# A feed-forward down-projection: tokens stationary and a full product, against weights stationary and seven block products in place of eight

**Profiler page.** The page is one execution under the profiler, slowest core; times in us unless marked ns, Lnnn a source line. Parts: engine busy times, 40 slices in busy tenths (PEclk is TensorE's granted clock), DMA queues, the critical chain, the costliest instruction groups (busy, mean ns, idle before and its releaser), DMA issues.

```text
span 1612.3 us, 21536 instructions
## 1 busy us (share of the span) xinstructions
PE 1543.6 (96%) x8353; PEld 939.7 (58%) x8353; DVE 926.8 (57%) x1687; ACT 428.3 (27%) x1133; POOL 432.8 (27%) x420
## 2 busy tenths in 40 slices
PE   5999999999999979999889999999999999999998
PEld 3554455344677656666555666646777777744443
DVE  3437799999998387877667644323554545510111
ACT  2131323001111545456367444001121111100000
POOL 1100000001000576666377660200433333200000
PEclk9989998999999989999999999999999999999999
DMA  6531023026321677887877872700322222222100
GB/s 172 208 104 63 11 107 124 27 87 237 116 89 40 240 273 274 295 311 282 246 231 207 286 220 74 254 0 9 110 76 61 73 78 79 79 91 78 44 28 31
DMA packets 87938, 218.36 MB, mean 135 GB/s; under 512 B 13338, under 2 KB 37678, under 8 KB 83854
## 3 DMA queue, kind: packets, MB, share of 16 engines
q0 software_dynamic: 26864, 116.66, 21.2%
q1 hardware_dynamic: 60974, 100.33, 18.9%
HBM read 199.99 MB, written 16.84 MB: 134 GB/s over the span
## 4 chain that ended last, share of the span: by engine, by line
PE 80%; issue 8%; DVE 6%; DMA 3%; POOL 2%; ACT 2%; SPq 0%; POOLq 0%; DVEq 0%; ACTq 0%
PE PS L2271 19%; PE PS L665 13%; PE PS L2306 12%; PE PS L2203 4%; PE PS L784 4%; PE PS L1134 4%; PE PS L1068 3%; PE PS L686 2%; PE PS L1728 2%; PE PS L716 2%; PE PS L2178 2%; POOL mem L1966 2%; PE PS L1610 1%; PE PS L2809 1%; PE PS L1710 1%
## 5 line engine op out<-in xcount | busy, mean ns | idle before, releaser
L2271 PE MATMUL PS<-mem 128*128 128x296 f32 x1232 | 309.5, 412 | 0.6 <-DVE mem L2527 0.6
L2271 PEld LDWEIGHTS PS<-mem 128*128 128x128 f32 x1232 | 231.7, 189 | 75.9 <-issue 1.2
L665 PE MATMUL PS<-mem 128*128 128x512 f32 (+3 forms) x580 | 235.5, 562 | 0.0
L2306 PE MATMUL PS<-mem 128*128 128x512 f32 (+1 forms) x440 | 189.4, 592 | 0.0
L1966 POOL DMA_INDIRECT mem<-in_cache_dsa_k,mem x128 | 140.4, 1097 | 144.6 <-issue 134.7
L665 PEld LDWEIGHTS PS<-mem 128*128 128x128 f32 (+1 forms) x580 | 100.9, 187 | 120.9 <-issue 120.7
L1966 POOL DMA_INDIRECT mem<-in_cache_dsa_v,mem x128 | 124.3, 971 | 74.5 <-PE PS L1710 37.0
L2306 PEld LDWEIGHTS PS<-mem 128*128 128x128 f32 (+1 forms) x440 | 79.6, 181 | 108.9 <-issue 108.5
L716 PE MATMUL PS<-mem 128*128 128x216 f32 (+1 forms) x512 | 129.0, 412 | 0.0
L2527 DVE TENSOR_TENSOR mem<-mem,PS 128x296 f32<-128x296 f32 x88 | 40.7, 462 | 142.8 <-PE PS L2271 141.6
L716 PEld LDWEIGHTS PS<-mem 128*128 128x128 f32 x512 | 94.9, 189 | 33.8 <-ACT mem L512 0.7
(11 more groups left out here) (333 smaller groups left out, 2030.9 us busy)
## 6 DMA issues: line engine op xcount, KB each, us to landing
mem<-in_w_in SPq DMA_DIRECT2D x10, 2048.0 KB, 8.2
mem<-in_w_ffn_g SPq DMA_DIRECT2D x11, 1024.0 KB, 5.4
mem<-in_w_ffn_u SPq DMA_DIRECT2D x11, 1024.0 KB, 5.3
mem<-in_w_ffn_d SPq DMA_DIRECT2D x10, 1024.0 KB, 5.2
tmp_gates<-mem SPq DMA_DIRECT2D x16, 296.0 KB, 2.1
mem<-tmp_gates SPq DMA_DIRECT2D x16, 296.0 KB, 4.1
mem<-in_w_o SPq DMA_DIRECT2D x2, 2048.0 KB, 10.5
mem<-in_x_prompt SPq DMA_DIRECT2D x6, 512.0 KB, 12.4
```

What stands on the lines that cost most here:

```text
L665: ins = pe.matmul(PS[0:n, b[bank], out_at:out_at + width], left[:, k, cols], w[:, k, at:at + width], start=k == 0, stop=k == k_range - 1)
L2271: ins = pe.matmul(PS[:, ffn_bank(mat, i), 0:HT], left[:, k, :], right[:, k, :], start=i in (1, 5, 6) and k == 0, stop=i in (2, 3, 4) and k ...
L2306: return pe.matmul(PS[0:TW[m], (5 * n + m) % 8, :], upT[:, f, token_cols(m)], w[:, i, :], start=f == 0, stop=f == NF - 1)
```

**Old kernel.**

- median of 3 executions: 1608.37 us (1607.03 to 1612.97)
- the profiled execution: 1614.34 us, span 1612.3 us
- TensorE (PE) busy: 1543.6 us, 96% of the span
- VectorE (DVE) busy: 926.8 us, 57%
- ScalarE (ACT) busy: 428.3 us, 27%
- GpSimd (POOL) busy: 432.8 us, 27%
- mean DMA rate over the span: 135 GB/s
- granted TensorE clock, mean: 0.979
- chain that ended last: PE 80%, issue 8%, DVE 6%, DMA 3%

**Computes.**

```python
def conv_ffn(h, conv_state, lw):
    g = jnp.einsum('bld,df->blf', h, lw['w_ffn_g'])      # d = 1024, f = 2816
    u = jnp.einsum('bld,df->blf', h, lw['w_ffn_u'])
    ...                                                  # gc: causal convolution of g, width 3
    out = jnp.einsum('blf,fd->bld', jax.nn.silu(gc) * u, lw['w_ffn_d'])
    return out, gp[:, L:]

f, conv_new = conv_ffn(rms_norm(x, lw['norm2_g']), state, lw)
x = x + f
y = rms_norm(x, final_g)
```

**Patch.** The down-projection is turned round: the weights are the stationary side and 296 tokens the moving one. The outputs are taken in four quarters (`q`) of 256 columns; in each, the 2x2 blocks are the two halves of the columns, the even and odd feature blocks, and the two halves of the tokens, and seven products, each summed over 11 blocks, stand in place of eight. VectorE forms the sums of the weights (four operations of 128x1408 per quarter) and, once, those of the gated features (four of 128x3256). ScalarE copies three products of each quarter out of PSUM, and VectorE adds the others. The result has its columns on the partitions, so TensorE turns it back by transposes into token rows, ten per quarter, and VectorE adds them to `x2`. The weights of a quarter come in two DMA loads into one of two buffers. The last quarter's turn, the final norm and the stores are split: tiles 3 and 4 are finished ahead of the rest, and tiles 0 to 2 are squared and scaled in two pieces of columns, 896 and 128. The regions of memory that hold the new tiles are left out of the diff, as are lists of names.

```diff
@@ -2120,22 +2130,24 @@
...
+            for q in range(NY):
+                for j in range(2):
+                    if q == 0 and j == 0:
+                        sp.wait_ge(sem("piece_used"), upto("piece_used", pieces[-3]))
+                    elif q == 1 and j == 0:
+                        sp.wait_ge(sem("piece_used"), upto("piece_used", pieces[-1]))
+                        sp.dma_start(g_row, I["final_g"].partition_broadcast(128)).then_inc(
+                            sem("g_row_in"), tick("g_row_in", by=16))
+                    elif q >= 2 and j == 0:
+                        sp.wait_ge(sem("late_product"), upto("late_product", q - 2, 4))
+                    src = I["w_ffn_d"][0].rearrange("(p j r) n -> r j p n", j=2, r=128)[:, j, :, 256 * q:256 * q + 256]
+                    sp.dma_start(late_w[q % 2, j], src).then_inc(sem(late_in(q, j)), tick(late_in(q, j), q, by=16))
...
-            for m in range(NTILE):
+            for m in (3, 4, 0, 1, 2):
@@ -2299,46 +2311,121 @@
                     up_product(pe, mat, p, 3, last_of_piece=True)
                     if mat == "g":
                         last_rows(p - 1)
-            def down(n, f, m):
...
-                w = piece_slot(("down", (n, p)))[:, 0:512 * k].rearrange("p (k n) -> p k n", k=k)
-                return pe.matmul(PS[0:TW[m], (5 * n + m) % 8, :], upT[:, f, token_cols(m)], w[:, i, :],
-                                 start=f == 0, stop=f == NF - 1)
...
-            for f in range(NF):
...
-                pe.wait_ge(sem("gated"), upto("gated", f))
...
-                for m in range(NTILE):
...
-                    ins = down(0, f, m)
...
-            for m in range(NTILE):
...
-                for f in range(NF):
...
-                    ins = down(1, f, m)
-                ins.then_inc(sem("y_dots"), tick("y_dots", 1, m))
+            pe_late(pe, last_rows)
+
+        def late_bank(q, i):
+            return {1: 0, 2: 0, 6: 1, 7: 1, 4: 1, 3: 2, 5: 2}[i] + 3 * (q % 2)
+
+        def u_blocks():
+
+            v = upT.rearrange("p (a j) n -> p a j n", j=2)
+            return v[:, :, 0, 0:HT], v[:, :, 0, HT:NCOL], v[:, :, 1, 0:HT], v[:, :, 1, HT:NCOL]
+
+        def late_blocks(q):
+
+            even, odd = late_w[q % 2, 0], late_w[q % 2, 1]
+            return even[:, :, 0:128], odd[:, :, 0:128], even[:, :, 128:256], odd[:, :, 128:256]
+
+        def late_product(pe, q, i, blocks=range(NPAIR)):
+
+            w11, w12, w21, w22 = late_blocks(q)
+            u11, u12, u21, u22 = u_blocks()
+            left, right = {1: (w11, u11), 2: (w12, u21), 3: (y_s4, u22), 4: (w22, y_t4), 5: (y_s1, y_t1),
+                           6: (y_s2, y_t2), 7: (w21, u12)}[i]
+            if blocks[0] == 0:
+                if i in (1, 2):
+                    pe.wait_ge(sem(late_in(q, i - 1)), upto(late_in(q, i - 1), q))
+                if i == 1 and q >= 2:
+                    pe.wait_ge(sem("y_copied"), upto("y_copied", q - 2, 11))
+                elif i == 2:
+                    pe.wait_ge(sem("y_copied"), upto("y_copied", q, 1))
+                elif i == 3:
+                    pe.wait_ge(sem("v_summed"), upto("v_summed", "y", q, 4))
+                    if q >= 2:
+                        pe.wait_ge(sem("y_summed"), upto("y_summed", q - 2, 22))
+                elif i == 4:
+                    pe.wait_ge(sem("y_summed"), upto("y_summed", q, 7))
+                    pe.wait_ge(sem("h_summed"), upto("h_summed", 8))
+                elif i == 5:
+                    pe.wait_ge(sem("y_copied"), upto("y_copied", q, 3))
+                    pe.wait_ge(sem("v_summed"), upto("v_summed", "y", q, 1))
+                elif i == 6:
+                    pe.wait_ge(sem("v_summed"), upto("v_summed", "y", q, 2))
+                    pe.wait_ge(sem("h_summed"), upto("h_summed", 6))
+                    if q >= 2:
+                        pe.wait_ge(sem("y_summed"), upto("y_summed", q - 2, 21))
+                elif i == 7:
+                    pe.wait_ge(sem("y_summed"), upto("y_summed", q, 6))
+                    pe.wait_ge(sem("v_summed"), upto("v_summed", "y", q, 3))
+                    pe.wait_ge(sem("h_summed"), upto("h_summed", 7))
+            for p in blocks:
+                if q == 0 and i in (1, 2):
+                    pe.wait_ge(sem("gated"), upto("gated", 2 * p + i - 1))
+                ins = pe.matmul(PS[:, late_bank(q, i), 0:HT], left[:, p, :], right[:, p, :],
+                                start=i in (1, 3, 6) and p == 0, stop=i in (2, 4, 5) and p == NPAIR - 1,
+                                skip_group_check=True)
+            if blocks[-1] == NPAIR - 1:
+                ins.then_inc(sem("late_product"), tick("late_product", q, i))
...
+        def pe_late(pe, last_rows):
+
+            def turn_tiles(q, part):
+                if part == 0:
+                    pe.wait_ge(sem("y_summed"), upto("y_summed", q, 21))
+                    pe.wait_ge(sem("y_copied"), upto("y_copied", q, 11))
+                    if q == 0:
+                        pe.wait_ge(sem("conv_turned_out"), upto("conv_turned_out", NPAIR - 1))
+                if q and part < 2:
+                    pe.wait_ge(sem("y_added"), upto("y_added", q - 1, 2 if part == 0 else 1))
+                elif part == 2:
+                    pe.wait_ge(sem("y_added"), upto("y_added", q, 0))
+                for n, m in enumerate((4,) if part == 2 else (2 * part, 2 * part + 1)):
+                    for i in range(2):
+                        at = 256 * n + 128 * i
+                        ins = pe.transpose(PS[0:TW[m], 6 + part % 2, at:at + 128], y_rows(i, m), ident)
+                ins.then_inc(sem("y_turned"), tick("y_turned", q, part))
+
+            def turn_last(i, ms, bank, part):
+                for n, m in enumerate(ms):
+                    ins = pe.transpose(PS[0:TW[m], bank, 128 * n:128 * n + 128], y_rows(i, m), ident)
+                ins.then_inc(sem("y_turned"), tick("y_turned", NY - 1, part))
+
+            late_product(pe, 0, 1)
+            last_rows(NPAIR - 1)
+            for i in (2, 3, 6, 5, 7):
+                late_product(pe, 0, i)
+            late_product(pe, 1, 1)
+            late_product(pe, 0, 4)
+            for q in range(1, NY):
+                if q >= 2:
+                    late_product(pe, q, 1)
+                late_product(pe, q, 3)
+                turn_tiles(q - 1, 0)
+                turn_tiles(q - 1, 1)
+                if q == NY - 1:
+                    late_product(pe, q, 2)
+                late_product(pe, q, 6)
+                turn_tiles(q - 1, 2)
+                late_product(pe, q, 5)
+                late_product(pe, q, 7)
+                if q < NY - 1:
+                    late_product(pe, q, 2)
+                    late_product(pe, q, 4)
+            q = NY - 1
+            pe.wait_ge(sem("y_summed"), upto("y_summed", q, 12))
+            pe.wait_ge(sem("y_copied"), upto("y_copied", q, 11))
+            pe.wait_ge(sem("y_added"), upto("y_added", q - 1, 2))
+            turn_last(0, (0, 1, 2, 3), 6, 0)
+            turn_last(0, (4,), 7, 1)
+            late_product(pe, q, 4, range(0, 5))
+            pe.wait_ge(sem("y_summed"), upto("y_summed", q, 22))
+            turn_last(1, (3, 4), 0, 2)
+            late_product(pe, q, 4, range(5, NPAIR))
+            pe.wait_ge(sem("y_summed"), upto("y_summed", q, 21))
+            turn_last(1, (0, 1, 2), 1, 3)
 
@@ -2379,12 +2466,40 @@
                 keep_first(act, "u", p)
             sigmoid(act, NF - 2)
             rows_back(act, NPAIR - 1)
...
-                                      accum_out=small[0:TW[m], m:m + 1]).then_inc(
+            for q in range(NY):
+                for i in (1, 2, 3) if q == 0 else (1, 3, 2):
+                    keep_late(act, q, i)
+            act.wait_ge(sem("y_added"), upto("y_added", NY - 1, 0))
+            for m in range(3):
+                act.activation(y_junk[m, 0], x2[:, m, 0:896], ACT.Square,
+                               accum_out=small[:, 16 + m:17 + m]).then_inc(
+                    sem("y_squared"), tick("y_squared", m, 0))
+            for m in (3, 4):
+                act.wait_ge(sem("y_added"), upto("y_added", NY - 1, m - 1))
+                act.activation(y_junk[m][0:TW[m]], x2[0:TW[m], m, :], ACT.Square,
+                               accum_out=small[0:TW[m], m:m + 1]).then_inc(
                     sem("y_squared"), tick("y_squared", m))
                 root(act, m, "y")
+            act.wait_ge(sem("y_added"), upto("y_added", NY - 1, 4))
+            for m in range(3):
+                act.activation(y_junk[m], x2[0:TW[m], m, 896:D], ACT.Square,
+                               accum_out=small[0:TW[m], m:m + 1]).then_inc(
+                    sem("y_squared"), tick("y_squared", m))
+            for m in range(3):
+                root(act, m, "y")
+
+        def keep_late(act, q, i):
+
+            act.wait_ge(sem("late_product"), upto("late_product", q, i))
+            if i == 1 and q:
```

(219 more changed lines are left out.)

**After the run.** The edit saved 1.4% of the run time.

The changed kernel took 1587.25 us (median of 4, 1585.71 to 1590.60) beside 1610.67 us for the kernel before: a ratio of 0.9858, 95% interval 0.9827 to 0.9889, so about 23 us or 1.4% faster. Its profiled execution has a span of 1588.8 us.

What follows compares the result with a forecast made beforehand. The prediction took TensorE to bound the kernel in the down-projection. Its terms, -34.6 us for passes, +5.4 transposes, +3 start and +7.5 end, summed to -18.7 us, forecasting 1590 us, range 1581 to 1599.

Steps and rivals of the forecast that it cites:

- The products: Down-projection on TensorE: 616 passes of 296 columns take 154.8 us instead of 440 in 189.4, taking away 34.6 us.
- The transposes: Turning the down-projection's result back on TensorE: forty transposes at 0.134 us each add 5.4 us.
- The start: Start of the down-projection: first two products wait for the last gate, the second also for a copy, adding 3 us.
- VectorE's sums hidden: Down-projection quarters: about 12 us of VectorE work, sums of 1.7 and 3.9 us, hides behind 39 us of TensorE's.
- The end: From the last matmul to the span's end: about 15 us instead of 7.5, so 7.5 us more.
- The sum: Whole kernel: -34.6 + 5.4 + 3 + 7.5 = -18.7 us, giving 1590 us.
- The way to the other side: Every down-projection quarter: VectorE's sums or the weights' loads arrive late, about 5 us each, which brings 1610 us.

**Why the prediction was right, and what its terms measured.**

**The main cause.** TensorE bounds the down-projection, and its passes take less time in all: 616 of 296 columns in 155.9 us, in place of 440 of 512 columns in 189.4 us. With the sides exchanged but all eight products kept, the kernel took 1608.67 us, 0.9993 (0.9983 to 1.0004) of the kernel before; with seven it took 1587.25 us, 0.9858 (0.9827 to 0.9889). So the saved product makes the gain, as far as the times resolve it; in one trace of each, it is 20.4 of the 22.2 us between the first product and the span's end. The exchange does save time on TensorE: 177.2 us for the eight products against 189.4. The reason stands in the matmuls of the kernel before (L2306), by shape, where a pass for the tile of 80 tokens takes as long as one for 128:

```profile
L2306 PE MATMUL PS<-mem 128*128 128x512 f32 x352 | 155.0, 592 | 0.0
L2306 PE MATMUL PS<-mem 128*80 128x512 f32 x88 | 41.6, 591 | 0.0
```

(The two busy times overlap where the tiles alternate, so they do not give the pace. The last 21 passes, all of the tile of 80, take 9.04 us in a row, 0.430 each, and so do the 440 on average, 189.1 us.) With tokens as the stationary side, 592 tokens cost five full tiles, 640; as the moving side they cost 592, or 0.925 of that, and 177.2 us are 0.936 of 189.4. What the exchange saves, 12.2 us by busy time and 13.5 by the chain (175.6 us against 189.1), is spent for the most part on turning the result back (4 us) and on a longer end (7.6 us). The forecast took the gain in passes as one term and did not part the exchange from the saved product. It also read the 440 passes as of up to 512 columns; all have 512, and the odd tile differs in its stationary side.

**The products, forecast at 34.6 us less.** Right: 33.5 us by busy time, 34.6 by the chain (154.5 us against 189.1). The pace came from the up-projection, which has the same shape (0.251 us a pass), and the new passes run at 0.253.

**The transposes, forecast at 5.4 us.** Too much by a quarter: the 37 that stand ahead of the last product's end take 4.05 us of the chain, eight in a row 0.87 us, 0.109 each; the other three are part of the end. The 0.134 us of the forecast is the mean of a group of transposes elsewhere in the kernel that holds other uses and shapes; what makes it higher was not measured. The length of one, from its start to its modelled end, is another number (L2388 are the transposes of the first three quarters):

```profile
L2388 PE MATMUL PS<-mem 128*128 128x128 f32 x24 | 3.1, 272 | 0.0
```

The Trainium skill, in TensorE: Matmul & The Clock Gate, Part 4, gives about 275 ns for one 128x128 transpose of bf16 data in one kernel; the trace has 272 ns for the mean length of a float32 one, close to it. In a row they come at 0.109 us, and that pace is what a sum needs.

**The start, forecast at 3 us.** The step that missed by most of its size: 0.70 us. The forecast let the first two products wait for the last gate, since each runs through all blocks, and the second for a copy as well. But the product waits block by block, and the last gate (L2729) was written 5 us after the first product began, just as the pass that reads it came up: its 22 passes took 5.66 us, against 5.49 with eight products, so 0.17 us were lost. The copy (L2501) then ends at 1420.65, and the second product begins at 1420.74:

```profile
1418.34 0.78 DVE L2729 TENSOR_TENSOR mem<-mem 128x592 f32<-128x592 f32 x1
...
1419.17 0.30 PEld L2364 LDWEIGHTS PS<-mem 128*128 128x128 f32 x2 [0.38 <-DVE mem L2729]
...
1420.25 0.40 ACT L2501 COPY mem<-PS 128x296 f32<-128x296 f32 x1
...
1420.71 1.29 PEld L2364 LDWEIGHTS PS<-mem 128*128 128x128 f32 x6 [1.09 <-issue]
```

The profile names no engine for this gap ("issue"); with eight products, where the second adds to the first in PSUM and waits for no copy, it is gone.

**VectorE's sums hidden, about 12 us of work in a quarter.** That they hide is right. The size fits the second and third quarter, 10.9 and 10.7 us; the first, with the sums of the features, holds 30.9 us of 39, which the forecast's 12 us leave out, and hides too, but for at most the 0.17 us above. With four more sums of weights for each of the last three quarters (up to 21.0 us of 38) TensorE waited no more than without them. The lengths were put a little high, 1.7 and 3.9 us against 1.62 and 3.55:

```profile
L2766 DVE TENSOR_TENSOR mem<-mem 128x3256 f32<-128x3256 f32 x4 | 14.2, 3551 | 0.1
...
L2599 DVE TENSOR_TENSOR mem<-mem 128x1408 f32<-128x1408 f32 x4 | 6.5, 1620 | 0.0
```

They were scaled in proportion from a shorter operation (1024 elements in 1227 ns), and its fixed part was scaled with it: these two rows differ by 1931 ns for 1848 elements, 1.045 ns each, which leaves some 0.15 us that do not grow. The Trainium skill gives a float32 addition in VectorE: DVE Perf Modes, under the TRN2 errata, as (N+151)/0.96 ns; for 1408 and 3256 elements that is 1624 and 3549 ns by estimate, and the trace agrees, with 1620 to 1626 and 3551 ns.

**The end, forecast at 15 us, 7.5 more.** Right: 15.1 us, 7.6 more. Behind the last product stand two norms, an addition, three transposes, an addition, three squares and three scalings, and VectorE is busy for 8.67 of the first 11.05 us (the third busy time of this window); the other 4 us, behind its last operation, go by with the store, for which the last queue waits 3.3 us.

```profile
1573.70:1584.75 11.05, 0.90 (x3) 0.50 (x3) 8.67 (x21) 3.64 (x14) 0.00 (x0) 0.71 0.34 111
```

With the addition of the last product moved ahead of the norms, the wait of TensorE's last transposes fell from 5.1 to 1.5 us, but the end only from 15.1 to 14.1 us.

**The sum.** Forecast: 18.7 us less, 1590 us. Between the first product and the span's end the two traces differ by 22.2 us. The 3.5 us between are the start (2.3) and the transposes (1.35), both put too high, less 0.1 of the end. The 1590 us lie nearer to the measured 1587.25 than the sum does to the measured difference, 23.4 us, and that is luck: the forecast started from 1608.37 us for the kernel before, which took 1610.67 beside the changed one. The way to the other side that was named, sums or loads late in each quarter by 5 us, did not come: no product after the start waits on either.

**What to carry to other kernels.**

When a change does two things at once, run one of them alone: here the part that looks like the larger rebuild, exchanging the sides, comes out about even, and the saved product, worked with sums that VectorE had room for, makes the gain. When one side of a matmul has a ragged last tile, count its passes both ways; here the moving side paid for the columns that it had (0.25 us for 296, 0.43 for 512) and the stationary side for full tiles (0.43 us for 80 tokens as for 128), and a result that comes out turned has to be paid for as well. A long wait named by the profile is worth only as much as the queue behind it allows: an order that took 3.6 us off such a wait took 1.0 us off the end.

**What the runs showed of the hardware.**

TensorE shows as fully busy, at the full granted clock (1.00), both with the eight products of the exchanged sides in 177.2 us and with the padded passes before in 189.4 us, though the work asked for is the same. The Trainium skill, in Perfetto Trace Analysis under Identifying the Most-Contended Engine, warns that matmul busy time is a bad measure of how close a kernel is to its limit, and these runs agree. A smaller point from the end of the changed kernel: scaling 128x896 elements by one number per partition (L2843) takes 681 ns on VectorE, multiplying them by a second tile (L2828) takes 1081 to 1083 ns:

```profile
L2843 DVE TENSOR_SCALAR mem<-mem 128x896 f32<-128x896 f32 x3 | 2.0, 681 | 0.0
L2828 DVE TENSOR_TENSOR mem<-mem 128x896 f32<-128x896 f32 x1 | 1.1, 1083 | 0.0
```
